# A hybrid decoder step on one core: other numbers of expert rows per slot in the second token group's SSD and output stages

## What was changed

Two tuples of constants. In the SSD stage the four places of a step of `pairs_dve` get 2, 1, 2, 2 rows in place of 1, 1, 2, 1. The step has places only where a pair is scanned: seven steps use the tuple, and the last one has 1 and 1 row as before, then `sum(R_SSD) - 2` rows behind `ends_dve` (5, was 3). In the output stage the 16 chunks get 1 and 2 rows in turn (24 in all, was 32).

```diff
         ROWS = 4 * P + 2 * XT
-        R_ATT, R_SSD, R_CROSS, R_WO = (1, 1, 1, 1, 2, 1), (1, 1, 2, 1), 4, 16
-        R_OUT = (2,) * DC
+        R_ATT, R_SSD, R_CROSS, R_WO = (1, 1, 1, 1, 2, 1), (2, 1, 2, 2), 4, 16
+        R_OUT = tuple(1 + n % 2 for n in range(DC))
         R_SEL, R_GATE, R_LAST = 3, 1, 6
         OUT_END = AH * sum(R_ATT) + NP_ * sum(R_SSD) + sum(R_OUT)
```

## What the kernel has to compute

```python
D_MODEL = 2048
SEQ = 512
DEC_BATCH = 8
S_HEADS = 16
P_HEADS = 8
P_NKEYS = 128
P_EXPERTS = P_NKEYS * P_NKEYS
P_TOPK = 16
...
        g = jax.nn.softmax(fs, axis=-1)
        act = jax.nn.gelu(jnp.einsum('td,thkd->thk', tb, u_tab[eid]).astype(F32), approximate=False)
        w = (g * act).astype(tb.dtype)
        return jnp.einsum('thk,thkd->td', w, v_tab[eid])
...
    x = x + mixed @ lw['w_out']
    ...
    x = x + ox.astype(x.dtype) @ lw['wo_x']
    hf = rmsnorm(x, lw['norm_ffn'])
    x = x + peer(hf.reshape(b * L, D_MODEL), lw['peer_wq'], lw['peer_keys'], lw['peer_u'], lw['peer_v']).reshape(b, L, D_MODEL)
```

## Where the time went without the edit

| | before |
|---|---|
| median of three runs | 3526.35 us |
| profiled execution, its own time | 3526.35 us |
| its span | 3524.7 us |
| TensorE matmul busy | 3247.4 us (92%) |
| VectorE busy | 2218.1 us (63%) |
| GpSimd busy | 1024.3 us (29%) |
| ScalarE busy | 542.5 us (15%) |
| mean granted TensorE clock | 0.959 |
| moved by DMA | 1131.91 MB, mean 321 GB/s |

### Profiler output for the unedited kernel

How to read it: one execution, slowest core, us unless ns; L and a number is a source line. 1 busy time by engine, 2 the same in 40 slices (tenths; PEclk the granted TensorE clock), 3 DMA queues, 4 the chain that set the end, 5 groups by cost and what they waited for, 6 DMA issues and landing times.

```text
span 3524.7 us, 41022 instructions
## 1 busy us (share of the span) xinstructions
PE 3247.4 (92%) x15778; PEld 2804.6 (80%) x15778; DVE 2218.1 (63%) x3796; ACT 542.5 (15%) x1301; POOL 1024.3 (29%) x688
## 2 busy tenths in 40 slices
PE   8989889998998987669976999999999999999999
PEld 6866668877777766457866888999999989999998
DVE  2234654177885976689987985655556565655654
ACT  2221210202231310212665000000000000000000
POOL 0102210001331333421322242444444244444431
PEclk9999999999998999799987999999999999999999
DMA  4538774437895989775889899999999999999996
GB/s 180 195 102 313 277 289 155 160 137 275 349 406 210 399 351 413 285 301 195 341 311 331 305 384 412 388 391 403 394 401 388 382 407 406 390 396 392 388 386 260
DMA packets 226259, 1131.91 MB, mean 321 GB/s; under 512 B 25106, under 2 KB 68338, under 8 KB 115202
## 3 DMA queue, kind: packets, MB, share of 16 engines
q0 software_dynamic: 93776, 631.45, 45.6%
q1 hardware_dynamic: 129938, 481.57, 35.8%
q10 hardware_dynamic: 2352, 16.27, 1.2%
HBM read 1093.54 MB, written 35.64 MB: 320 GB/s over the span
## 4 chain that ended last, share of the span: by engine, by line
PE 68%; DVE 14%; DMA 9%; issue 3%; ACT 3%; SPq 2%; POOL 1%; POOLq 0%; DVEq 0%; ACTq 0%; another core or an unknown queue 0%
PE pj L2331 22%; PE pj L342 21%; PE pst L2298 19%; DVE wide L2246 3%; DMA gs<-in_peer_u,arena 3%; DVE gs L2234 2%; SPq L2463 1%; DMA ring<-in_w 1%; DMA out_ssm_s<-arena 1%; DMA ring<-in_up 1%; PE pj L1899 1%; DVE arena L2386 1%; ACT mix L2433 1%; POOL gs L2284 1%; DMA arena<-gates 1%
## 5 line engine op out<-in xcount | busy, mean ns | idle before, releaser
L2331 PE MATMUL pj<-arena,ring 128*128 128x248 f32 x4096 | 883.3, 375 | 29.9 <-DVE arena L2321 17.4
L2298 PE MATMUL pst<-hb,ring 128*128 128x248 f32 x4096 | 885.2, 375 | 14.2 <-DMA ring<-in_up 10.4
L2331 PEld LDWEIGHTS pj<-arena,ring 128*128 128x128 f32 x4096 | 783.7, 191 | 112.3 <-DVE arena L2321 17.8
L2298 PEld LDWEIGHTS pst<-hb,ring 128*128 128x128 f32 x4096 | 782.4, 192 | 95.2 <-DMA ring<-in_up 11.5
L2284 POOL DMA_INDIRECT gs<-in_peer_v,arena x272 | 481.7, 1771 | 877.2 <-DVE wide L2246 792.3
L2284 POOL DMA_INDIRECT gs<-in_peer_u,arena x272 | 461.4, 1696 | 872.5 <-DVE arena L2234 681.1
L2246 DVE SCALAR_TENSOR_TENSOR wide<-gs,arena,wide 128x2048 f32<-128x2048 f32 x271 | 636.7, 2349 | 71.5 <-DMA gs<-in_peer_v,arena 57.6
L2234 DVE CUSTOM_DVE_ANT_0 gs<-gs,wide 128x2048 f32<-128x2048 f32 x272 | 623.2, 2291 | 60.5 <-DMA gs<-in_peer_u,arena 43.7
L342 PE MATMUL pj<-hb,ring 128*128 128x256 f32 x2048 | 474.7, 386 | 4.4 <-DVE hb L276 3.2
L342 PEld LDWEIGHTS pj<-hb,ring 128*128 128x128 f32 x2048 | 390.2, 193 | 65.7 <-issue 10.6
L2340 DVE TENSOR_TENSOR xb<-pj,xb 128x248 f32<-128x248 f32 x256 | 104.6, 415 | 531.1 <-PE pj L2331 531.1
(11 more groups left out here) (394 smaller groups left out, 2116.3 us busy)
## 6 DMA issues: line engine op xcount, KB each, us to landing
ring<-in_w SPq DMA_DIRECT2D x160, 1024.0 KB, 6.7
ring<-in_up SPq DMA_DIRECT2D x128, 1024.0 KB, 9.0
ring<-in_down SPq DMA_DIRECT2D x256, 512.0 KB, 9.1
gates<-mix ACTq DMA_DIRECT2D x15, 1024.0 KB, 6.6
mix<-gates SPq DMA_DIRECT2D x16, 960.0 KB, 13.9
xb<-in_cache_k POOLq DMA_DIRECT2D x16, 512.0 KB, 6.3
wide<-in_cache_k POOLq DMA_DIRECT2D x16, 512.0 KB, 5.5
xb<-in_cache_v POOLq DMA_DIRECT2D x16, 512.0 KB, 10.4
```

Of the source, the lines that this page charges most:

```text
L2298: m = pe.matmul(pst[:, j % 2, 0:TD], ring[:, j % 2, c * P:(c + 1) * P], hb[:, c, XT:TA], start=(c == 0), stop=(c == DC - 1))
L2331: m = pe.matmul(sums(n), value_tile(n)[:, k * P:(k + 1) * P], wt[:, r % SLOTS * EG + k, :], start=(k == 0), stop=(k == EG - 1))
```

## Forecast, written ahead of the run

VectorE was taken to set the SSD stage's pace with DMA full, and TensorE to bound the last phase and be the output stage's floor. 3526 + 37 (SSD stage) - 21 (output stage) = 3542 us, range 3520 to 3560.

## On the chip

The edit cost 1.0% of the run time.

The changed kernel takes 3560.31 us (median of four runs, 3558.28 to 3574.93) against 3525.09 us (3521.82 to 3532.51): ratio 1.010, 95% interval 1.0085 to 1.0115, so 35 us slower. The direction was forecast, the size was not: 3542 us, range 3520 to 3560. The profiled execution of the changed kernel has a span of 3553.9 us (3524.7 before), so the traces hold 29.2 of the 35 us. That execution took 3555.62 us, and 28 executions of the changed kernel lie between 3551.55 and 3574.93 us, with their middle at 3561 us; the other 6 us lie in this spread between executions, and no trace shows them.

The account below looks back on a forecast made before the run.

Parts of the forecast that it names:

- Where the change is paid: Group 1's SSD stage: VectorE busy 17.7 of 19 us, DMA full at 408 GB/s; nothing else in a step shrinks.
- The price of a row there: SSD steps: two more rows cost 4.8 us of VectorE or 5.1 us of DMA each; 34 us over seven steps.
- The rows behind the last step: Behind the last SSD step: two more rows while TensorE runs on into three free banks, counted as 3 us.
- The output stage: Output stage: eight of 32 rows fewer, 8 MB at 382 GB/s, counted as -21 us; at most 28 us comes back.
- The last phase: Last phase: 8 of 333 rows fewer, off the path since TensorE is always busy; 0, at best -1 us.
- The range: Whole kernel: 8 times in 10 between 3520 and 3560 us, around 3542 us.
- the sum: Whole kernel: 3526 + 37 - 21 = 3542 us, from the SSD stage's cost and the output stage's gain.
- a step that absorbs rows: SSD steps absorb one of two extra rows (+17 us), output stage -28 us: about 3514 us; faster by over 0.3%: 0.14.

## Looking back

### Why the prediction had the direction right and the size wrong

The main cause of the measured 35 us: the change puts two more expert rows into each of seven SSD steps in which both VectorE and the DMA engines are already full. A step grows from 19.25 to 26.6 us, 44.2 us over six steps, and the output stage that got lighter, with the two extra rows ahead of it, gives back only 14 us. With the SSD places changed alone the kernel took 3570.45 us (ratio 1.012), with the output places changed alone 3509.49 us (ratio 0.9943), against 3528.93 us for the kernel before beside them.

- **Where the change is paid.** The prediction said that the SSD stage has no room for rows, since VectorE is busy nearly all of a step and DMA runs at 408 GB/s. Right. With VectorE's passes in those steps cut to a quarter the step was still 23.9 us, at 413 GB/s; with the gathers cut to half their bytes and the passes whole it was 23.6 us, at 261 GB/s (one execution each, the second on another chip). Each resource alone asks for 4.4 to 4.7 us for the two rows.

- **The price of a row there: the step that failed.** The prediction took 4.8 us a step, 34 us in all. That is VectorE's share for two rows; by its own working the bytes asked for 5.1 us, so it did not even take the larger of the two (36 us). Either is about right as a floor, but the prediction assumed that a step reaches a floor when the other resource stands at its own. A step took 7.4 us more. Of these 4.6 us are VectorE's work, 2.3 us longer waits for gathers, and the rest waits for TensorE and small gaps. The gathers are issued late: the new places put two rows behind each other (2, 1, 2, 2 for 1, 1, 2, 1), the gather that the first row releases is then often issued by GpSimd 0.1 us into VectorE's pass over the second, and its issue lasts until 0.8 us behind that pass, 3.0 us instead of 0.94, or 4.2 when other two-input operations of VectorE and a pass follow each other without a gap. The DMA queue drains (slices of 134 to 250 GB/s, 370 on average instead of 400), and there is little room to catch up: the 59 MB of the six steps take 143 us at the 413 GB/s of the run with short passes. VectorE's wait for gathers rose from 7.3 to 21.1 us over six steps. With the same seven rows in every step but no two adjacent, GpSimd's issues took 44.02 us instead of 78.09, DMA moved 394 GB/s, a step took 25.1 us and the kernel 3549.22 us, 11 us less (15 beside each one's own kernel before). With half of the bytes, on another chip, the issues were held even longer (102.32 us) and a step, at 23.6 us, was no longer than with whole bytes and short passes. So of the 2.7 us above the floors 1.5 are shown to come from where the rows stand, and only with the queue full. That the held issues are the reason, and not that slots come free in pairs, is argued from the traces: the spaced places change both. The remaining 1.2 us of a step stay open; with the rows spaced, VectorE waited 2.2 us a step for the matmuls that end a pair's scan.

- **The rule behind the held issue.** The Trainium skill, "SBUF — State Buffer", section "Who interferes with whom", says that a VectorE instruction with two SBUF inputs contends with a GpSimd instruction that reads SBUF; its section "Summary: rules for kernel authors" says of such a pair that the second one to issue is blocked until the first finishes. The pass over a row has two such inputs, the gather reads its indices from SBUF, and the traces of the six steps, before and after, agree: an issue that starts 0.05 to 0.13 us into a pass takes 2.98 to 3.06 us, one that starts up to 0.02 us behind the pass's start, or before it with no other two-input operation running, takes 0.94.

- **The rows behind the last step.** The prediction counted 3 us for the two more rows there, as TensorE runs on into free banks. It does run on: it waited for a bank 0.3 us. But the stretch from the last mixing to the norm behind the output stage was 132.3 us in the changed kernel and 126.4 with the output places changed alone, so the two rows cost 5.8 us; beside the kernel before, with the SSD places changed alone, they cost 7.3. TensorE's wait for weight tiles in it was 9.8 us against 5.2. That fits the 2 MB that the two rows put into the DMA queue ahead of the tiles, 5.6 us by an estimate from the stretch's 377 GB/s; the cause was not tested by itself. The term was undersized by about 3 us.

- **The output stage.** The prediction gave -21 us for eight rows fewer, by their bytes (8.4 MB at 382 GB/s are 22); with the output places changed alone the same stretch fell from 146.2 to 126.4 us, -19.8. About right in size. Both waits that it named shrank: TensorE's wait for weight tiles from 15.5 to 5.2 us and its wait for VectorE at the end of the stage from 12.7 to 6.3 us. The other 3 us are TensorE's own matmul time, at a granted clock of 0.97 instead of 0.90.

- **The last phase.** The prediction took 0 to -1 us for 8 rows fewer, since TensorE is busy 400 of 400 us in its middle. The trace shows -3.5 us. With 16 rows fewer it was 17 us shorter, and TensorE's wait for the streamed weights was 10.4, 9.6 and 0.6 us at 333, 325 and 317 rows. With 8 rows more (341) it was 11 us longer in the one execution that was profiled, with 20.7 us of that wait, but that execution was 9 to 13 us slower than the three others of the same kernel, whose times leave nothing for the phase. The middle of the phase was read for the whole of it: before the change TensorE was below 100 us of 100 in the phase's first 300 us, and again (97.78) between 2830 and 2930 us. These are single executions: that 16 rows fewer shorten the phase is borne out by the kernel's time (41.5 us slower, where the stages ahead lost some 59), the 3.5 us are not firm.

- **The range.** Its upper end was 3560 us, and the median stands 0.3 us above it. By the traces the sum was 29 us and not 16: the seven steps cost 45 us instead of 34, the rows behind them 6 instead of 3, and the output stage and the rest gave 22 instead of 21. The median adds 6 us that no trace shows. The range allowed for a step that absorbs rows, and hardly for one that takes more than either resource asks for.

### What to carry to other kernels

When a stage has two resources at their limit, the price of more work can be above the larger of the two shares: here each asked for 4.4 to 4.7 us a step and both together took 7.4, or 5.8 with the rows spaced. Look at the mean time of the DMA-issuing instruction on GpSimd (1.11 us per gather before, 1.86 after) as well as at the queues: work of VectorE placed back to back can hold the issues that feed it, and an operation of 0.4 us between two passes was mostly enough to let them through. And move work from a full stage to one with room, not back: eight rows moved from the output stage to the last phase made the kernel 19.4 us faster.

### What was not expected of the hardware

- The length of a gather's issue depends on a few hundredths of a microsecond: started 0.02 us behind the start of a pass it took 0.94 us, and the pass 2.34 instead of 2.29; started 0.05 us behind it, the issue took 3.06 us.
- TensorE's granted clock fell from 0.99 to 0.85 of full speed in the steps, and its matmul time for the same work rose from 102.36 to 117.72 us, while its waits for VectorE grew from at most 2.4 to at most 6.3 us at a time. VectorE, which set the pace, waited for TensorE 1.5 us in all over the six steps, so this cost little there. In the output stage the granted clock was 0.96 instead of 0.90.
- With passes cut to a quarter, the same gathers and weight tiles moved at 413 GB/s for 143 us on end, against 370 GB/s in the changed kernel: what is read as a bandwidth in a trace can be the pace at which the transfers are issued.
